# Norms by column halves, and a router over stationary tokens, in a three-layer forward pass

### Which function is being tuned?

```python
def layer_norm(x, g, b):
    mu = jnp.mean(xf, axis=-1, keepdims=True)
    var = jnp.mean(jnp.square(xf - mu), axis=-1, keepdims=True)
    return (xf - mu) * lax.rsqrt(var + LN_EPS) * g + b

def rms_norm_2(x, g):
    return xf * lax.rsqrt(jnp.mean(jnp.square(xf), axis=-1, keepdims=True) + RMS_EPS) * g

for l in range(DEPTH_2):                       # 2
    h = jnp.einsum('bsd,dc->bsc', x, w_in[l])
    ...
    mix = jnp.concatenate([o_a, o_b, o_c], axis=-1)
    x = layer_norm(DEEPNORM_ALPHA * x + jnp.einsum('bsm,md->bsd', mix, w_out[l]), ln1_g[l], ln1_b[l])
    x = layer_norm(DEEPNORM_ALPHA * x + moe_ffn(x, w_router, router_bias, w_gate[l], w_up[l], w_down[l]), ln2_g[l], ln2_b[l])
```

### What was edited?

Adds, statistics and scaling of a norm go by halves of 512 columns, each with its own semaphore step, and `turn` waits for a half at a time. Ahead of the layers, the split of the first weight tile moves in front of the last hidden tile, and that of the second between the two token tiles of the norm. In each layer, the output projection runs in column halves in another order, the first token tile is transposed before the last part of it, the router has tokens as stationary operand, and the subtraction for `xt_lo` moves behind `put`. The output is stored in three transfers.

```diff
-            sp.wait_ge(tok_ready, 6 + 4 * LAYERS)
-            sp.dma_start(out[0].rearrange("(t p) d -> p t d", p=P), x_tok[:, :, :]).then_inc(out_done, 16)
+            rows = out[0].rearrange("(t p) d -> p t d", p=P)
+            sp.wait_ge(tok_ready, 10 + 8 * LAYERS)
+            sp.dma_start(rows[:, 0, :], x_tok[:, 0, :]).then_inc(out_done, 16)
+            for half in range(2):
+                cols = slice(half * 512, half * 512 + 512)
+                sp.wait_ge(tok_ready, 11 + half + 8 * LAYERS)
+                sp.dma_start(rows[:, 1, cols], x_tok[:, 1, cols]).then_inc(out_done, 16)
...
                 out_part(0, 1)
-                out_part(1, 1)
                 pe.wait_ge(tr_lo, l * 12 + 16)
-                for t in range(TT):
-                    out_part(2, t)
-                    out_part(3, t)
-                for t in range(TT):
-                    if t == 1:
-                        keep_warm(2, 18)
-                    pe.wait_ge(tok_ready, l * 4 + (7 + t))
-                    turn(x_tok, t)
-                keep_warm(5, 5)
-                pe.wait_ge(tr_lo, l * 12 + 20)
...
-                for k in range(KD):
-                    x = three(ps[0:16, 4, 0:S], wh[:, k, :], wl[:, k, :], act_hi[:, k, :], act_lo[:, k, :], k == 0, k == KD - 1)
+                for half in range(2):
+                    out_part(2, 0, (half,))
+                    out_part(3, 0, (half,))
+                for j in range(1, 4):
+                    out_part(j, 1, (0,))
+                for j in range(1, 3):
+                    out_part(j, 1, (1,))
+                turn(x_tok, 0, l * 8 + 12)
+                out_part(3, 1, (1,))
                 tile_ready(T_L + J_RT, v)
+                pe.wait_ge(tr_lo, l * 12 + 18)
+                for k0 in (0, 4):
+                    route(0, k0)
+                keep_warm(5, 12)
+                turn(x_tok, 1, l * 8 + 12)
+                for i, k0 in enumerate((0, 4)):
+                    pe.wait_ge(tr_lo, l * 12 + 19 + i)
+                    x = route(1, k0)
                 x.then_inc(tile_used, 1)
-                pe.wait_ge(rt_exp, l + 1)
-                for t in range(TT):
-                    x = pe.transpose(ps[:, 5, t * 16:(t + 1) * 16], gt_sb[:, t * P:(t + 1) * P], ident[0:16, 0:16])
-                x.then_inc(sc_turned, 1)
...
+                def route(t, k0):
+                    m = slice(t * P, (t + 1) * P)
+                    for k in range(k0, k0 + 4):
+                        x = three(ps[:, 4, t * 16:(t + 1) * 16], act_hi[:, k, m], act_lo[:, k, m], wh[:, k, :], wl[:, k, :],
+                                  k == 0, k == KD - 1)
...
+                split_lo(T_L)
                 hidden(count - 1)
-            split_lo(T_L)
-            split_lo(T_L + 1)
-            add_and_rms(T_L, 32, 2, x_tok, g_fin)
+            add_and_rms(T_L, 32, 2, x_tok, g_fin, lambda: split_lo(T_L + 1))
...
                 for t in range(TT):
+                    if t == 0:
+                        add(0, 0)
+                    add(t, 1)
+                    spread_of(link, t, EPS_RMS, True)
+                    if t == 0:
+                        add(1, 0)
+                    else:
+                        for half in range(2):
+                            turned_lo_half(nth, 0, half)
+                        between()
...
                 ins.then_inc(put_ready, 1)
+                for t in range(TT):
+                    dve.wait_ge(xt_h, l * 2 + t + 1)
+                    dve.tensor_tensor(xt_lo[:, t, :], x_tok[:, t, :], xt_hi[:, t, :].bitcast(F32), ALU.subtract).then_inc(xt_l, 1)
```

More of the change, by code:

```diff
@@ L401, in build @@
         ext = pt[0:20, 0:512]
-        gt_sb = pt[0:16, 0:S]
         bias_dram = nc.dram_tensor("bias_rows", (20, 2 * S), F32, kind="Internal")
@@ L439, in build @@
         sink_l, sink_e = sem("sink_l"), sem("sink_e")
-        rt_full, rt_exp, sc_turned, one_ready, counted, ord_ready, put_ready = (
-            sem("rt_full"), sem("rt_exp"), sem("sc_turned"), sem("one_ready"), sem("counted"), sem("ord_ready"), sem("put_ready"))
+        rt_full, rt_exp, one_ready, counted, ord_ready, put_ready = (
+            sem("rt_full"), sem("rt_exp"), sem("one_ready"), sem("counted"), sem("ord_ready"), sem("put_ready"))
         xt_h, xt_l, xg_full, xg_h, xg_l = sem("xt_h"), sem("xt_l"), sem("xg_full"), sem("xg_h"), sem("xg_l")
@@ L449, in build @@
         g_sig = sem("g_sig")
-        early_out = sem("early_out")
+        early_out, row_out = sem("early_out"), sem("row_out")
         pe_seq = sem("pe_seq")
@@ L610, in _ @@
                 sp.dma_start(ln_b, rows_of(I["ln1_b_2"][l])).then_inc(gln_in, 16)
-                sp.wait_ge(tok_ready, l * 4 + 8)
+                sp.wait_ge(tok_ready, l * 8 + 16)
                 sp.dma_start(ln_g, rows_of(I["ln2_g_2"][l])).then_inc(gln_in, 16)
@@ L640, in _ @@
                 down(N_EXP - 1)
-            sp.wait_ge(tok_ready, 6 + 4 * LAYERS)
-            sp.dma_start(out[0].rearrange("(t p) d -> p t d", p=P), x_tok[:, :, :]).then_inc(out_done, 16)
-            sp.wait_ge(out_done, 16)
+            rows = out[0].rearrange("(t p) d -> p t d", p=P)
[5 more added lines that the diff above has]
+                sp.dma_start(rows[:, 1, cols], x_tok[:, 1, cols]).then_inc(out_done, 16)
+            sp.wait_ge(out_done, 48)
         @block.gpsimd
@@ L828, in down_tile, with turn @@
                             x = pe.matmul(o, b, cc, start=False, stop=g)
-                    if last and t == 0:
-                        x.then_inc(early_out, 1)
+                        if last and not (t and half):
+                            x.then_inc(early_out, 1)
                 x.then_inc(tile_used, 1)
-            def turn(src, t):
+            def turn(src, t, before):
                 for half in range(2):
+                    pe.wait_ge(tok_ready, before + 2 * t + half + 1)
                     for i in range(4):
@@ L903, in _ @@
             for t in range(TT):
-                pe.wait_ge(tok_ready, t + 1)
-                turn(xn1, t)
+                turn(xn1, t, 0)
             pe.wait_ge(tr_lo, 4)
@@ L980, in _ @@
                 keep_warm(2, 12, mix_hi[:, 0:2, :])
-                pe.wait_ge(tok_ready, 3 + t)
-                turn(xn2, t)
+                turn(xn2, t, 4)
             keep_warm(4, 6, mix_hi[:, 0:2, :])
@@ L1018, in _ @@
                         keep_warm(0, 20)
-                    pe.wait_ge(tok_ready, l * 4 + (5 + t))
-                    turn(x_tok, t)
+                    turn(x_tok, t, l * 8 + 8)
                     if t == 0:
@@ L1123, in turn_mix, with out_part @@
                         x.then_inc(tr_full, 1)
-                def out_part(j, t):
+                def out_part(j, t, halves=(0, 1)):
                     n = T_L + J_WO + j
@@ L1131, in out_part @@
                     m = slice(t * P, (t + 1) * P)
-                    for half in range(2):
+                    for half in halves:
                         d = slice(half * 512, half * 512 + 512)
@@ L1136, in out_part @@
                                       wh[:, k, d], wl[:, k, d], j == 0 and k == 0, j == 3 and k == 1)
-                    if t == 1:
+                        if j == 3 and not (t and half):
+                            x.then_inc(row_out, 1)
+                    if t == 1 and halves[-1] == 1:
                         x.then_inc(tile_used, 1)
-                    elif j == 3:
-                        x.then_inc(early_out, 1)
+                def route(t, k0):
+                    n = T_L + J_RT
+                    wh = whi[:, n % 3, 0:128].rearrange("p (k c) -> p k c", k=KD)
+                    wl = wlo[:, n % 3, 0:128].rearrange("p (k c) -> p k c", k=KD)
+                    m = slice(t * P, (t + 1) * P)
+                    for k in range(k0, k0 + 4):
+                        x = three(ps[:, 4, t * 16:(t + 1) * 16], act_hi[:, k, m], act_lo[:, k, m], wh[:, k, :], wl[:, k, :],
+                                  k == 0, k == KD - 1)
+                    return x
                 nu = l * U_PER + U_L0
@@ L1170, in _ @@
                 out_part(0, 1)
-                out_part(1, 1)
                 pe.wait_ge(tr_lo, l * 12 + 16)
-                for t in range(TT):
-                    out_part(2, t)
-                    out_part(3, t)
-                for t in range(TT):
-                    if t == 1:
-                        keep_warm(2, 18)
-                    pe.wait_ge(tok_ready, l * 4 + (7 + t))
-                    turn(x_tok, t)
-                keep_warm(5, 5)
-                pe.wait_ge(tr_lo, l * 12 + 20)
-                tile_ready(T_L + J_RT, v)
-                s = (T_L + J_RT) % 3
-                wh = whi[:, s, 0:128].rearrange("p (k c) -> p k c", k=KD)
-                wl = wlo[:, s, 0:128].rearrange("p (k c) -> p k c", k=KD)
-                for k in range(KD):
-                    x = three(ps[0:16, 4, 0:S], wh[:, k, :], wl[:, k, :], act_hi[:, k, :], act_lo[:, k, :], k == 0, k == KD - 1)
+                for half in range(2):
```

(136 more changed lines are left out.)

### What did one profiled run look like?

How to read it: one execution, slowest core, us unless ns; L and a number is a source line. 1 busy time by engine, 2 the same in 40 slices (tenths; PEclk the granted TensorE clock), 3 DMA queues, 4 the chain that set the end, 5 groups by cost and what they waited for, 6 DMA issues and landing times.

```text
span 1238.2 us, 17806 instructions
## 1 busy us (share of the span) xinstructions
PE 1161.7 (94%) x7158; PEld 1027.4 (83%) x7158; DVE 779.6 (63%) x954; ACT 586.5 (47%) x710; POOL 113.1 (9%) x191
## 2 busy tenths in 40 slices
PE   3999989999899999898999999999898989999994
PEld 3999979998899999797878787878897868878773
DVE  5334544587544444669665548986688475458884
ACT  3344444653343434246623446774356315357770
POOL 4000010100000000058000000000363000000000
PEclk8999989999999999999999999999998999999997
DMA  8753444556265555344014558996341026559980
GB/s 260 230 157 117 137 133 121 164 185 213 85 219 172 197 175 187 97 131 138 4 65 170 204 182 279 356 359 207 113 145 38 35 80 226 178 196 341 352 293 34
DMA packets 115079, 215.89 MB, mean 174 GB/s; under 512 B 9546, under 2 KB 79178, under 8 KB 115008
## 3 DMA queue, kind: packets, MB, share of 16 engines
q1 hardware_dynamic: 112432, 209.90, 50.8%
q0 software_dynamic: 1424, 4.59, 1.1%
q10 hardware_dynamic: 1152, 0.42, 0.1%
HBM read 213.80 MB, written 1.09 MB: 174 GB/s over the span
## 4 chain that ended last, share of the span: by engine, by line
PE 75%; DVE 14%; ACT 3%; issue 3%; DMA 2%; POOL 2%; SPq 0%; POOLq 0%; ACTq 0%; DVEq 0%
PE ps L790 19%; PE ps L792 19%; PE ps L791 19%; DVE wlo L1707 3%; PE ps L892 2%; PE ps L826 2%; PE ps L827 2%; PE ps L828 2%; ACT whi L1341 2%; PE ps L858 2%; PE ps L1208 1%; PE ps L1209 1%; PE ps L877 1%; DMA raw<-in_w_in 1%; PE ps L1281 1%
## 5 line engine op out<-in xcount | busy, mean ns | idle before, releaser
L1707 DVE TENSOR_TENSOR wlo<-raw,whi 128x2048 fp32r<-128x2048 f32 (+2 forms) x175 | 389.1, 2227 | 216.3 <-ACT whi L1341 214.6
L1341 ACT ACTIVATE whi<-raw 128x2048 fp32r<-128x2048 f32 (+2 forms) x175 | 323.5, 1853 | 139.9 <-PE ps L792 98.3
L790 PE MATMUL ps<-act_hi,whi 128*128 128x256 f32 (+1 forms) x784 | 225.8, 288 | 8.1 <-DVE act_lo L1714 8.1
L791 PE MATMUL ps<-act_lo,whi 128*128 128x256 f32 (+1 forms) x784 | 223.6, 285 | 0.0
L792 PE MATMUL ps<-act_hi,wlo 128*128 128x256 f32 (+1 forms) x784 | 223.6, 285 | 0.0
L790 PEld LDWEIGHTS ps<-act_hi,whi 128*128 128x128 f32 (+1 forms) x784 | 150.8, 192 | 14.0 <-DVE act_lo L1714 9.7
L791 PEld LDWEIGHTS ps<-act_lo,whi 128*128 128x128 f32 (+1 forms) x784 | 150.9, 193 | 0.6
L792 PEld LDWEIGHTS ps<-act_hi,wlo 128*128 128x128 f32 (+1 forms) x784 | 150.7, 192 | 0.3
L790 PE MATMUL ps<-whi,moe_r 128*128 128x512 f32 x320 | 128.7, 402 | 0.0
L791 PE MATMUL ps<-wlo,moe_r 128*128 128x512 f32 x320 | 126.7, 396 | 0.0
L792 PE MATMUL ps<-whi,moe_r 128*128 128x512 f32 x320 | 126.3, 395 | 0.0
(11 more groups left out here) (269 smaller groups left out, 1940.6 us busy)
## 6 DMA issues: line engine op xcount, KB each, us to landing
raw<-in_w_in SPq DMA_DIRECT2D x45, 1024.0 KB, 5.5
raw<-in_w_down SPq DMA_DIRECT2D x35, 1024.0 KB, 5.1
raw<-in_w_gate SPq DMA_DIRECT2D x48, 512.0 KB, 4.6
raw<-in_w_up SPq DMA_DIRECT2D x48, 512.0 KB, 6.0
raw<-in_w_gu SPq DMA_DIRECT2D x22, 1024.0 KB, 5.1
raw<-in_w_out SPq DMA_DIRECT2D x12, 1024.0 KB, 5.0
arena<-in_w_gate SPq DMA_DIRECT2D x16, 512.0 KB, 4.9
arena<-in_w_up SPq DMA_DIRECT2D x16, 512.0 KB, 6.6
```

Of the source, the lines that this page charges most:

```text
L790: pe.matmul(o, ah, bh, start=first, stop=False)
L791: pe.matmul(o, ah, bl, start=False, stop=False)
L1341: act.activation(whi[:, c % 3, 0:n], raw_of(c, v)[:, 0:n], ACT.Copy).then_inc(hi_made, 1)
L1707: dve.tensor_tensor(wlo[:, c % 3, 0:n], raw_of(c, v)[:, 0:n], whi[:, c % 3, 0:n].bitcast(F32), ALU.subtract)\
```

### What were the times without the change?

| what | value |
|---|---|
| median of 3 runs | 1237.49 us |
| the profiled execution's own time | 1239.95 us |
| its span in the profile | 1238.2 us |
| mean granted TensorE clock | 0.978 of full speed |
| TensorE matmul busy | 1161.7 us (94%) |
| VectorE busy | 779.6 us (63%) |
| ScalarE busy | 586.5 us (47%) |
| GpSimd busy | 113.1 us (9%) |
| chain that ended last | TensorE 75%, VectorE 14%, ScalarE 3%, issue 3%, DMA 2%, GpSimd 2% |

### What was predicted before the run?

TensorE, busy 94% of the span, was taken to wait around each norm for a chain through VectorE. Terms 4.2 + 0.8 + 0.5 + 3.1 - 1.8 - 1.5 = 5.3 us of 1237.5 gave 1232.2 us, range 1228 to 1236.5.

### What happened to the run time?

The edit cost 0.75% of the run time.

| | before | changed |
|---|---|---|
| median | 1237.17 us, 20 runs | 1247.85 us, 20 runs |
| lowest to highest | 1233.63 to 1243.99 | 1236.57 to 1255.41 |
| ratio | | 1.0075, 95% interval 1.0054 to 1.0097 |
| span in the profile | 1238.2 us | 1249.3 us |
| mean granted TensorE clock in it | 0.978 | 0.970 |

A forecast was written before the change was run, and what follows sets the result against it.

The forecast's parts named there:

- First norm of each layer: Norm and router in each layer: stall and moved `xt_lo` against earlier scores, net 0.9 us lost per layer, 1.8 in both.
- The stall forecast for the split: First norm of each layer: TensorE waits about 3.3 us for the fourth output tile's split, wanted after six matmuls.
- the 2.4 us of `xt_lo`: Two full-row VectorE subtractions, about 1.2 us each, move from the router's shadow to between `put` and the gather.
- the router's scores 1.5 us earlier: Token-stationary router in each layer: needs about 1.3 us after the last turned half, so scores come 1.5 us earlier.
- A lower clock: TensorE idles longer before the gather; a lower clock there might cost 1.5 us in all.
- the strongest way to the other side: Both layers: stall and idle gather each lower TensorE's clock, some 4.5 us per layer, ending at 1239 us; chance of slower 0.04.
- Norm ahead of layer 0: Ahead of the first layer's norm: two weight splits move off VectorE's path, first projection about 4.2 us earlier.
- The end: Final adds and store: adds start 1.4 us earlier by halves, GpSimd gap filled, last transfer a quarter as large; 3.1 us gained.
- Norm ahead of the FFN: Norm before the FFN: only the GpSimd gap and half of the last turn go, 0.8 us gained.
- between the layers: The norm between the two layers: 0.5 us gained.

### Why was the prediction wrong?

The forecast was 5.3 us less, 1232.2 us; the kernel took 10.7 us more.

**The main cause.** In the first norm of each layer the change adds one wait and lengthens another. TensorE stands 3.0 us for the split of the fourth output tile, which the new order asks for after six matmuls of the third, and 3.8 us instead of 1.4 ahead of the gather (the matmuls against `put`), as the `xt_lo` subtractions (2.3 us) now stand between `put` and it. With `xt_lo` and its copy put back ahead of the router's scores alone the kernel took 1244.5 us, and with the second output tile put back ahead of the third as well 1238.5 us, ratio 1.001 (0.998 to 1.004), where the changed kernel takes 1247.85 us. All else of the change was still in that kernel, the router over stationary tokens too.

**The second part is the clock.** The mean granted clock over the runs is 0.983 before (52 runs taken beside the experiments) and 0.974 changed (19 runs, without the longest). A line fitted to 137 runs of eight kernels (before, changed, and six between them), with one slope and an offset for each kernel, gives 7.3 us for 0.01 of clock. By it, of the 9.6 us between the two means, 6.2 go with the clock and 3.4 (standard error 0.7) remain at equal clock. With the `xt_lo` wait undone the remainder is 0.6 us, and with both waits undone -2.7 us (standard errors 0.8): at equal clock, undoing the two waits gives back 6.1 us, more than the rest of the change gains. With both undone the mean clock is still 0.976, 4.6 us by the line, and so those gains do not show in the time. The fit shows that time and clock go together, not what lowers the clock. The Trainium skill, "TensorE: Matmul & The Clock Gate", section "Part 1: The HAM clock gate", says that a block sets the array's clock by how busy TensorE has recently been, at two levels; the traces agree as far as the clock stands at 0.50 or 1.00 of full speed for whole stretches, and falls behind thin work. The same attention of layer 0 ran at 1.00 in some executions, though, and at 0.50 for 20 us in others.

**Point by point.**

- *First norm of each layer, 0.9 us lost forecast.* This is the step that failed. Measured: 3.65 us with the clock full. The stall forecast for the split, 3.3 us, was right (3.03), and so were the 2.4 us of `xt_lo` (2.3). What failed is the gain set against them, the router's scores 1.5 us earlier; they came 1.3 us later. The forecast gave the router 1.3 us after the last turned half of a row. At 0.11 us each, 24 products ran at that place, 2.7 us in all, although they have 16 columns:

```profile
655.11 0.26 PE L795 MATMUL ps<-wlo,act_hi 128*128 128x16 f32 x1
655.22 0.26 PE L796 MATMUL ps<-whi,act_lo 128*128 128x16 f32 x1
655.33 0.26 PE L794 MATMUL ps<-whi,act_hi 128*128 128x16 f32 x1
```

  Each has a weight load of its own, of 128 columns. "LDWEIGHTS (loading the stationary operand)" on the same page of the Trainium skill prices a load in ns at the columns of the stationary operand divided by 1.2, an estimate of 107 ns for 128; the 110 ns between the starts agree, while the rows of the loads themselves last 190 ns and overlap. In the kernel before, the router's products had 256 columns behind a load of 16 and started 0.11 us apart too, so nothing was gained for one product. The 1.3 us would pay for twelve, those of the last half. The twelve of the half ahead of it ran there too: twelve dummy matmuls of 2.87 us stood ahead of its turn, though that half was ready 1.6 us before they ended. And the last half was split 2.5 us later than before, counted from the last turn of the mixed heads, where 0.9 us follow from the forecast (3.7 us for the router and its transposes before, less 1.3 and 1.5); scaling half a row took 0.75 us where a whole one took 1.28.
- *A lower clock, 1.5 us forecast.* Mis-sized, with no row behind it: 6.2 us in the mean. The prediction put as the strongest way to the other side that the stall and the idle gather each lower the clock, at 4.5 us per layer and 1239 us in the end (its own terms give 1239.7). Falls there were seen: with 2.5 us of dummy matmuls ahead of layer 0, the first norms of the changed kernel took 46.0 and 49.2 us, at a clock of 0.89 and 0.83, against 42.7 us at the full clock. But the changed kernel is 8 us above even that way's end. Falls in layer 0's attention were not foreseen at all.
- *Norm ahead of layer 0, 4.2 us forecast.* 2.3 us. The moved splits came off the path, but 20 dummy matmuls, meant for the old wait, did not shrink with it; no run shortened them. In the timeline of the changed kernel the first half of the row is ready about 512.6 us, and the turn (L843) comes behind the dummies (L871):

```profile
510.84 4.70 PE L871 MATMUL ps<-mix_hi 128*128 128x512 f32 x20
...
511.85 1.41 DVE L1748 SCALAR_TENSOR_TENSOR x_tok<-x_tok,small,arena 128x512 f32<-128x512 f32 x2
...
515.38 1.03 PE L843 MATMUL ps<-cst,x_tok 128*128 128x128 f32 x8
```

- *The end, 3.1 us forecast.* 2.3 us: right in kind, and smaller. The adds start 0.9 us earlier against the last scatter's end, not 1.4. From there VectorE takes 13.2 us instead of 12.5, as its half-row operations cost more than half (0.69 us for an add where the whole took 1.22), and from its last operation to the end of the span it is 2.5 us instead of 4.5.
- *Norm ahead of the FFN, 0.8 us, and between the layers, 0.5 us.* 0.35 and 0.8 us; the attention behind the latter took 1.1 us longer. Right within a microsecond.

**What stays open.** Why the mean clock is lower in every kernel that has the column halves (0.974 to 0.980, against 0.982 and 0.983 without them) was not isolated. With the first norm put back in all but the halves it was 0.977, so the router's narrow products are not the only source. One place is seen: of the six traces with the halves, all but that of the changed kernel itself have the clock below full speed in the first norms of both layers (0.83 to 0.96 over the stretch), and the two without halves have it at 1.00 there. So the full clock in the first norms of the changed kernel's trace may not be the usual case.

### What carries over to other kernels?

An operation moved off one wait has to be followed to the next wait that it can set: `xt_lo` was free in the shadow of the router and cost its whole length behind `put`. An order of matmuls that makes one result earlier also asks for its weights earlier, and dummy matmuls that filled a wait can stand on the path once the wait is gone. Where thin stretches of TensorE differ in clock from one execution to the next, one trace isn't the kernel: compare the mean clock of many runs, and price the change with it.

### What did the runs show of the hardware?

- A matmul with a weight load of 128 columns of its own started 0.11 us after the one ahead of it with 16 moving columns (router of the changed kernel) and 0.12 us with 256 (first projection of layer 0, starts at 518.21, 518.33 and 518.45 us): narrowing the moving operand gave next to nothing.
- On VectorE, a scaling of 512 columns took 0.75 us and one of 1024 took 1.28 us.
- The clock of one and the same kernel differed between executions: the mean of the changed kernel ranged from 0.965 to 0.981 over 20 runs. The two falls of 10 us in layer 0's attention are in its trace, and absent from those of three kernels with the same TensorE instructions up to there; they appear in the kernel before with 2.3 us of dummies ahead.
